# A recurrence's gelu moved behind the decays, between the later convolution units of a merged mixer stage

## What was changed

The gelu's steps become functions. On ScalarE, `decays(0)` follows three `tap0` directly and no longer waits for the gelu. Squares and tanhs are called after `tap0(7)` to `tap0(10)` with 1024 tokens; with 512 tokens they come in the same loop's passes 7 and 8, behind the last `tap0`, number 6. On VectorE the gelu's parts stand after units 7, 9 and 11, and `recurred` moves from unit 10 to unit 11; with 512 tokens the gelu and `recurred` stand behind the last unit.

```diff
--- before.py
+++ after.py
@@ -944,25 +944,26 @@
                     q.wait_ge(*at("act_xs", *K, x - 3))
                 e.activation(out=Z.ca[x % 3][:], in_=pair(pd[x % 3])[:, :, 0:256], func=AF.Identity, scale=pk[:, l, wc:wc + 1], bias=pk[:, l, PK_SCB + x // ntb:PK_SCB + x // ntb + 1]).then_inc(*tick("act_tap", *K, x))
 
-            for j in range(ntb):
+            for x in range(3):
+                tap0(x)
+
+            def gelu_square(j):
                 for i in (2 * j, 2 * j + 1):
-                    q.wait_ge(*at("act_gl", *K, i))
-                    if i >= 2:
-                        q.wait_ge(*at("dve_gelu", *K, i - 2, 2))
+                    q.wait_ge(*(at("dve_gelu", *K, i - 2, 2) if i >= 2 else at("dve_lb", *K, 3)))
                     e.activation(out=U.gs[i % 2][:], in_=U.glT[:, i // ntb, i % ntb * 512:(i % ntb + 1) * 512], func=AF.Square).then_inc(*tick("act_gelu", *K, i, 0))
-                tap0(j)
+
+            def gelu_tanh(j):
                 for i in (2 * j, 2 * j + 1):
                     q.wait_ge(*at("dve_gelu", *K, i, 1))
                     e.activation(out=U.gs[i % 2][:], in_=U.gs[i % 2][:], func=AF.Tanh, scale=0.7978845608028654).then_inc(*tick("act_gelu", *K, i, 1))
-            for x in range(ntb, 3):
-                tap0(x)
 
             def decays(half):
 
                 for u in range(2 * half, 2 * half + 2):
                     cu = lruh[:, l, 8 + u:9 + u]
                     q.wait_ge(*at("act_gate", *K, (u * 2 + 1) * ntb - 1))
-                    q.wait_ge(*(at("dve_lb", *K, u - 2) if u >= 2 else at("dve_gelu", *K, 2 * ntb - 1, 2)))
+                    if u >= 2:
+                        q.wait_ge(*at("dve_lb", *K, u - 2))
                     e.activation(out=U.ga[u][:], in_=U.ga[u][:], func=AF.Exp, scale=cu, bias=cu).then_inc(*tick("act_la", *K, u))
                     q.wait_ge(*at("act_la", *K, u))
                     e.activation(out=U.gb[u % 2][:], in_=U.ga[u][:], func=AF.Square).then_inc(*tick("act_la2", *K, u))
@@ -1005,6 +1006,10 @@
                     tap0(x)
                 if x == 5:
                     decays(1)
+                if x in (7, 9)[:ntb]:
+                    gelu_square((x - 7) // 2)
+                if x in (8, 10)[:ntb]:
+                    gelu_tanh((x - 8) // 2)
             for i in range(7 * ntb - 1, 5 * ntb):
                 turned(i)
 
@@ -1282,21 +1287,21 @@
                     ins = e.scalar_tensor_tensor(out=ca[:], in0=x3[:, :, tap:tap + 256], scalar=pk[:, l, wc + tap:wc + tap + 1], in1=ca[:], op0=ALU.mult, op1=ALU.add)
                     ins.then_inc(*(tick("dve_conv", *K, x) if tap == 3 else tick("dve_conv_t", *K, x, tap)))
 
-            for j in range(ntb):
-                for i in (2 * j, 2 * j + 1):
+            q.wait_ge(*at("pe_sdt", *K))
+            e.tensor_tensor(out=Z.dt[:], in0=bc(ps[6][:, 0:nch * 6].rearrange("p (a b) -> p a b", b=6).unsqueeze(1), [128, 2, nch, 6]), in1=bass.AP(pk, l * NPK + PK_DTB, [[L * NPK, 128], [6, 2], [0, nch], [1, 6]]), op=ALU.add).then_inc(*tick("dve_dt", *K))
+
+            def gelu(j):
+
+                for i in (2 * j - 2, 2 * j - 1) if j > 0 else ():
+                    gl, gs = U.glT[:, i // ntb, i % ntb * 512:(i % ntb + 1) * 512], U.gs[i % 2][:]
+                    q.wait_ge(*at("act_gelu", *K, i, 1))
+                    e.scalar_tensor_tensor(out=gl, in0=gs, scalar=1.0, in1=gl, op0=ALU.add, op1=ALU.mult).then_inc(*tick("dve_gelu", *K, i, 2))
+                for i in (2 * j, 2 * j + 1) if j < ntb else ():
                     gl, gs = U.glT[:, i // ntb, i % ntb * 512:(i % ntb + 1) * 512], U.gs[i % 2][:]
                     q.wait_ge(*at("act_gelu", *K, i, 0))
                     e.tensor_scalar(out=gs, in0=gs, scalar1=0.044715, scalar2=1.0, op0=ALU.mult, op1=ALU.add).then_inc(*tick("dve_gelu", *K, i, 0))
                     q.wait_ge(*at("dve_gelu", *K, i, 0))
                     e.tensor_tensor(out=gs, in0=gs, in1=gl, op=ALU.mult).then_inc(*tick("dve_gelu", *K, i, 1))
-                if j == 0:
-                    q.wait_ge(*at("pe_sdt", *K))
-                    e.tensor_tensor(out=Z.dt[:], in0=bc(ps[6][:, 0:nch * 6].rearrange("p (a b) -> p a b", b=6).unsqueeze(1), [128, 2, nch, 6]), in1=bass.AP(pk, l * NPK + PK_DTB, [[L * NPK, 128], [6, 2], [0, nch], [1, 6]]), op=ALU.add).then_inc(*tick("dve_dt", *K))
-                conv(j)
-                for i in (2 * j, 2 * j + 1):
-                    gl, gs = U.glT[:, i // ntb, i % ntb * 512:(i % ntb + 1) * 512], U.gs[i % 2][:]
-                    q.wait_ge(*at("act_gelu", *K, i, 1))
-                    e.scalar_tensor_tensor(out=gl, in0=gs, scalar=1.0, in1=gl, op0=ALU.add, op1=ALU.mult).then_inc(*tick("dve_gelu", *K, i, 2))
 
             def recur(u):
 
@@ -1327,11 +1332,12 @@
                 ins.then_inc(*tick("dve_lst", *K))
                 for ch in range(2):
                     q.wait_ge(*at("dve_lb", *K, 2 + ch))
+                    q.wait_ge(*at("dve_gelu", *K, 2 * ntb - 1, 2))
                     e.tensor_tensor(out=U.gb[ch][:], in0=U.gi[ch][:], in1=U.gi[2 + ch][:], op=ALU.add).then_inc(*tick("dve_hsum", *K, ch))
                     q.wait_ge(*at("dve_hsum", *K, ch))
                     e.scalar_tensor_tensor(out=B.ycT[:, 6 + ch, :], in0=U.gb[ch][:], scalar=0.5, in1=U.glT[:, ch, :], op0=ALU.mult, op1=ALU.mult)
 
-            for x in range(ntb, 7 * ntb):
+            for x in range(7 * ntb):
                 conv(x)
                 if x == 2:
                     q.wait_ge(*at("act_dt", *K, 1))
@@ -1341,8 +1347,14 @@
                 if x == 5:
                     recur(2)
                     recur(3)
-                if x == 5 * ntb:
+                if ntb == 2 and x in (7, 9, 11):
+                    gelu((x - 7) // 2)
+                if ntb == 2 and x == 11:
                     recurred()
+            if ntb == 1:
+                gelu(0)
+                gelu(1)
+                recurred()
             q.wait_ge(*at("act_sm", *K))
             e.tensor_tensor(out=Z.dte[:], in0=Z.dt[:], in1=Z.sm[:, 1], op=ALU.mult).then_inc(*tick("dve_dte", *K))
             lk = bc(flags[:, seg0 + 1:seg0 + nseg].unsqueeze(2), [128, nseg - 1, 6])
```

## The computation

```python
def mixer(h, states, p, pos):
    proj = h @ p['w_in']
    q, k, v, g, z, xbc, dt_raw, xl, gl = jnp.split(proj, offs, axis=-1)
...
    xbc = jax.nn.silu(dwconv(xbc, p['ssd_conv_w'], p['ssd_conv_b']))     # 896 channels, 4 taps
...
    xl = dwconv(xl, p['lru_conv_w'], p['lru_conv_b'])                    # 256 channels
    # per direction: r, i = sigmoid(gates(xl)); log_a = -LRU_C * r * softplus(-lambda)
    # a = exp(log_a); b = sqrt(-expm1(2 * log_a)) * i * xl; h_t = a_t h_{t-1} + b_t
...
    y_lru = ((hf + jnp.flip(hb, axis=1)) * jax.nn.gelu(gl.astype(F32))).astype(h.dtype)
    out = jnp.concatenate([y_ret, y_ssd, y_lru], axis=-1) @ p['w_out']
```

## The kernel as it stood

| what | value |
| --- | --- |
| time, median of 3 runs | 2147.79 us (2146.2 to 2152.48) |
| the profiled execution's own time | 2153.16 us |
| its span, slowest of 8 cores | 2151.6 us (cores 2130.3 to 2151.6) |
| TensorE busy | 1467.5 us, 68% |
| VectorE busy | 1232.3 us, 57% |
| ScalarE busy | 902.1 us, 42% |
| GpSimd busy | 386.3 us, 18% |
| SSD convolution's taps on VectorE (L1282), 126 | 92.7 us |

### Its profile

How to read it: one execution, slowest core, us unless ns; L and a number is a source line. 1 busy time by engine, 2 the same in 40 slices (tenths; PEclk the granted TensorE clock), 3 DMA queues, 4 the chain that set the end, 5 groups by cost and what they waited for, 6 DMA issues and landing times.

```text
span 2151.6 us, 30397 instructions; the slowest of 8 cores (2130.3 to 2151.6 us)
## 1 busy us (share of the span) xinstructions
PE 1467.5 (68%) x10338; PEld 955.1 (44%) x10338; DVE 1232.3 (57%) x1902; ACT 902.1 (42%) x1518; POOL 386.3 (18%) x412
## 2 busy tenths in 40 slices
PE   0177644669999765459937673466899976646993
PEld 0044432327884344238514343343788433423850
DVE  1276367847992225649527545874899313564943
ACT  1433464445550235445243356434655115634513
POOL 2043004610000120410003400461000002050000
PEclk9997776889999887679968786778899998867996
DMA  9456301073324383058724511106332442106753
GB/s 202 79 88 113 54 16 42 1 114 73 60 55 81 57 141 54 15 87 144 125 45 88 92 22 29 42 1 110 77 60 38 85 79 47 21 15 108 136 95 117
DMA packets 49094, 156.57 MB, mean 73 GB/s; under 512 B 14000, under 2 KB 22064, under 8 KB 39728
## 3 DMA queue, kind: packets, MB, share of 16 engines
q0 software_dynamic: 27360, 130.67, 35.2%
q1 hardware_dynamic: 21584, 23.96, 3.6%
HBM read 271.88 MB, written 13.39 MB: 133 GB/s over the span
## 4 chain that ended last, share of the span: by engine, by line
PE 35%; DVE 24%; issue 17%; ACT 8%; POOL 5%; DMA 5%; POOLq 4%; DVEq 1%; ACTq 0%; SPq 0%; PEldq 0%
PE psd L794 11%; DVE uacc L1470 8%; PE psd L761 4%; DVE actT L1460 4%; POOLq L383 4%; DMA wbuf<-wpk 4%; PE psd L680 4%; PE psd L498 3%; POOL X L1533 2%; DVE cacc L1282 2%; POOL Vss L1527 2%; PE psd L526 2%; DVE tmpx L1120 2%; PE psd L589 1%; PE psd L779 1%
## 5 line engine op out<-in xcount | busy, mean ns | idle before, releaser
L779 PE MATMUL psd<-h2T,wbuf 128*128 128x258 bf16 x4224 | 481.5, 275 | 46.6 <-DVE h2T L1251 46.6
L779 PEld LDWEIGHTS psd<-h2T,wbuf 128*128 128x128 bf16 x4224 | 410.4, 98 | 117.8 <-issue 55.3
L373 POOL DMA_DIRECT2D wbuf<-wpk x172 | 91.7, 538 | 1336.5 <-PE psd L779 513.4
L794 PE MATMUL psd<-actT,wbuf 128*128 128x512 bf16 x1056 | 237.6, 389 | 20.0 <-DVE uacc L1472 20.0
L1413 DVE SCALAR_TENSOR_TENSOR xT<-psd,modT,xT 128x512 f32<-128x512 f32 x96 | 72.1, 751 | 286.7 <-PE psd L794 199.7
L1472 DVE SCALAR_TENSOR_TENSOR uacc<-psd,pk,uacc 128x512 f32<-128x512 f32 x264 | 198.2, 751 | 27.8 <-DVE uacc L1470 0.5
L1105 ACT ACTIVATE uacc<-psd,pk 128x512 f32<-128x512 f32 x264 | 194.9, 766 | 42.0 <-PE psd L779 41.2
L1470 DVE SCALAR_TENSOR_TENSOR uacc<-psd,pk,uacc 128x512 f32<-128x512 f32 x264 | 196.5, 744 | 25.8 <-ACT uacc L1105 25.8
L794 PEld LDWEIGHTS psd<-actT,wbuf 128*128 128x128 bf16 x1056 | 105.4, 100 | 151.3 <-issue 32.7
L1093 ACT ACTIVATE uacc<-uacc 128x512 f32<-128x512 f32 x132 | 83.2, 630 | 193.2 <-DVE uacc L1472 193.2
L498 PE MATMUL psd<-wbuf,hT 128*128 128x384 bf16 x576 | 112.7, 349 | 41.2 <-DVEq L383 39.0
(11 more groups left out here) (201 smaller groups left out, 2169.3 us busy)
## 6 DMA issues: line engine op xcount, KB each, us to landing
wbuf<-wpk POOLq DMA_DIRECT2D x72, 1024.0 KB, 13.1
wbuf<-wpk POOLq DMA_DIRECT2D x32, 704.0 KB, 7.8
wbuf<-wpk POOLq DMA_DIRECT2D x24, 768.0 KB, 7.9
wbuf<-wpk POOLq DMA_DIRECT2D x32, 256.0 KB, 5.2
yT<-yo SPq DMA_DIRECT2D x24, 256.0 KB, 2.1
o_ssd<-Sst SPq DMA_DIRECT2D x24, 192.0 KB, 1.9
xT<-xT SPq DMA_DIRECT2D x8, 512.0 KB, 30.7
wbuf<-wpk POOLq DMA_DIRECT2D x8, 512.0 KB, 6.6
```

The source lines that it names most:

```text
L779: ins = e.matmul(out=pair(pd[u % 4])[:, s2, 0:258], lhsT=wv[:, kc, j * 128:(j + 1) * 128], rhs=B.h2T[:, kc, 2 * p + s2, :], start=(kc == 0 ...
L794: ins = e.matmul(out=ps[i % 7][:, :], lhsT=wv[:, kc, :], rhs=B.actT[:, kc, tb * 512:(tb + 1) * 512], start=(kc == 0), stop=(kc == 21))
```

## Measured

New time over old: 1.0034, so close to no change.

The changed kernel took 2157.07 us (median) against 2147.65 us before: ratio 1.0034, 95% interval 1.0021 to 1.0048. Rebuilt with a switch for each kind of stage and timed again, the whole change gave 1.0018 (1.0007 to 1.0029). It is slower by 0.2 to 0.3%. The profiled execution took 2156.4 us, its slowest core 2154.9 us. The comparisons leave out executions in which one die ran at a visibly lower clock.

The account below looks back on a forecast made before the run. It took the head as bound by a chain through ScalarE and the tail by VectorE's convolutions; 2 x 1.6 + 2 x 3.3 = +9.8 us, taken as +8.7 us, gave 2156.5 us, between 2149 and 2164.

Parts of the forecast that it names:

- first step: Head of each 1024-token stage: decays' table load waits for the third tap alone, so the chain moves forward about 6.6 us.
- second step: Tail of each 1024-token stage: the gelu's twelve VectorE operations go in among fifteen taps without a pause, adding 7.2 us.
- third step: Tail of each 1024-token stage: hand-offs between ScalarE and VectorE cost about 1 us, an estimate.
- fourth step: Each 512-token stage: head gives 0.3 us at most, gelu's 3.6 us lies behind the last convolution; +3.3 us.
- strongest way to the other side: VectorE's tail has hidden gaps; large stages keep 6.6 us each, small lose 3.3: 2141 us; faster by over 0.3%: 0.12.

## Looking back

### Why the prediction was right

The prediction was 2156.5 us with 2149 to 2164 as its range, and slower as the likeliest; the measured 2157.07 us and the ratio 1.0034 (1.0021 to 1.0048) lie in it. The mechanism was right. That the time came within 1 us of the forecast is in part luck: the stages grew by more than the sum said, and the whole time by less than the stages; timed again, the whole time grew by some 4 us only (ratio 1.0018).

The main cause: the gelu went from a place where VectorE was in part idle to one where VectorE was the limit. The four stages that hold it grew by 12.3 us together, 6.2 us in the two with 1024 tokens and 6.1 us in the two with 512. A stage with 1024 tokens has a head, up to the seventh of its 14 convolution units on VectorE, and a tail behind it. With the gelu put ahead of the first unit instead, where the engines wait for weights, the tail took 24.2 us as before the change, and with the gelu in it 32.9 us; the kernel took 0.65% less than before (ratio 0.9935) with the one order and 0.2 to 0.3% more with the other. The decays began as early in both, 8.4 and 8.3 us after the first product in place of 14.5 us (on the slowest cores). So bringing them forward was worth having, and the place that was paid for it cost more.

- The prediction's first step was that the head of a 1024-token stage gets 6.6 us shorter because the decays no longer wait for the gelu. The cause was right, the size somewhat high: in the medians of the eight cores 5.1 us in layer 1 (51.8 to 46.7 us) and 6.0 us in layer 2 (51.8 to 45.8 us). The prediction read one core. The decays' table load was forecast 8.0 us behind the first product and came 7.7 to 9.3 us behind it: it now waits for the third unit's product, and the second one took 1.95 us on some cores and up to 3.17 us on others.
- Its second step was that the gelu's 7.2 us are paid in full in the tail: right. The tail had had fifteen taps in one piece, and grew by 8.4 and 8.9 us in the medians.
- Its third step, 1 us of hand-offs in that tail, was mis-sized: what the tail grew by beyond the gelu is 1.3 and 1.7 us. With the first step, a long stage grew by 3.3 and 2.9 us, where 1.6 us was forecast. ScalarE takes its program in order, and stood 3.25 us at a square whose buffer VectorE had not yet freed. The silu behind it, whose input was ready at 319.7 us, began at 328.74 us; TensorE's work behind that silu came late, after 2.29 us of idle time and at a granted clock of 0.63. The next product took 2.96 us where it had taken 1.95 us, and VectorE waited 1.10 us for its tap. In the sixteen long stages that wait follows the product's length, from 0.23 us (1.95 us) to 1.98 us (3.67 us), so most of that wait comes from TensorE's lower clock behind the idle time, which the prediction did not have. The Trainium skill, in "TensorE: Matmul & The Clock Gate", section "Architectural detail: the array is 16× 32×32, not 1× 128×128", says that ScalarE's and VectorE's queues are strictly first in, first out. The trace agrees, with the silu that was ready and stood behind the square.
- Its fourth step, 3.3 us for each 512-token stage, where the gelu and the end of the recurrence then stand behind the last convolution, was right: 3.0 and 3.1 us. With the change in these stages alone they took 44.5 and 44.9 us in place of 41.4 and 41.5 us, and the long ones their old 77 us.
- Its sum was 9.8 us, cut to 8.7 us because some hand-offs might hide. They did not hide: the stages grew by 12.3 us together. The kernel grew by 9.4 us, and by less in the second timing. The step not in the forecast is the time outside the stage. It was 1902.4 us before and 1897.1 us after in the profiled executions (mean of the cores, span less stages), and more than half of the difference lies in the SSD scan behind the long stages, from its first update to the first product of the output projection: 92.1 and 93.0 us before, 92.0 and 90.2 us after, 90.0 and 90.7 us with the change in the long stages alone (means of the cores). But with the long stages untouched the same scans took 91.6 and 92.7 us in one run and 90.6 and 90.2 us in another. Whether the change gives something back there, or TensorE's clock scatters, stays open.
- That ScalarE's tables don't change was right: the decays, the square roots and the silus of these stages load a table 24 times in either kernel, and the moved tanhs none.
- The strongest way to the other side was gaps in the tail that the rows hide: it has none. With the gelu elsewhere the fifteen taps stood in one piece of 11.91 us on the cores shown, and the tail took 24.2 us on every core.

The Trainium skill, in "Perfetto Trace Analysis", section "Optimization Strategy", says that the most contended engine can change from one regime of a kernel to another. The trace agrees: VectorE was busy 57% of the span, but in that tail, before the change, without a pause.

### What to carry to other kernels

Taking work off a chain is half of a change; the other half is where it is put. Look for a stretch in which the engines that the work needs stand idle for something else (here, just ahead of the chain, ScalarE stood idle 11.75 us and VectorE 10.33 us until the first convolution's product came), and not for the place that is merely later. In an in-order engine a moved operation that waits also holds everything behind it, so count the hand-offs, and what the engine that is fed late does then: TensorE's product took up to 3.67 us in place of 1.95 us behind an idle stretch. Look at the smallest size of the stage too: with half the tokens there was 0.3 us to gain and nothing to hide behind.

### What the runs showed of the hardware

```profile
854.00:862.00 8.00, 8.00 (x66) 6.85 (x67) 5.78 (x9) 4.38 (x8) 0.00 (x0) 0.82 0.01 2
```

```profile
854.00:862.00 8.00, 8.00 (x44) 6.60 (x42) 3.00 (x4) 2.15 (x4) 0.00 (x0) 0.50 0.00 0
```

TensorE is busy throughout in both, with 66 and 44 products. On core 3 it stayed at the lower level, 1.2 GHz; a unit's products there, and on core 0, in the timelines of TensorE:

```profile
857.84 3.64 PE L645 MATMUL psd<-hT,wbuf 128*128 128x259 bf16 x16
```

```profile
858.89 1.95 PE L645 MATMUL psd<-hT,wbuf 128*128 128x259 bf16 x16
```

On core 3 the taps of the next two units kept VectorE waiting 1.37 and 3.92 us, on core 0 0.83 and 0.86 us: this is the whole difference of 3.6 us between the two stages. In the scan behind the first long stage it was the same, in stretches of 25 us of before (core 0) and of after (core 4):

```profile
385.00:410.00 25.00, 17.70 (x113) 11.01 (x114) 20.88 (x29) 11.08 (x31) 18.22 (x14) 0.86 0.01 1
```

```profile
387.00:412.00 25.00, 15.62 (x133) 9.90 (x132) 22.80 (x30) 12.36 (x33) 20.94 (x15) 1.00 0.00 1
```

At a granted clock of 1.00 TensorE did 133 products in 15.62 us, at 0.86 only 113 in 17.70 us. The stretches don't begin at the same step of the scan, but the same group of eight products (L680) took 2.82 us each time in the one, and 2.82 to 4.51 us in the other. So a change of this size is read from the medians of all cores and stage by stage, not from one core's span.
